# Squares of the norms added elementwise over channel tiles before TensorE sums them, and a new order of work around the first norm

## What was changed

Each norm has a number of channel tiles (`SUMMED`) whose squares are added elementwise into one tile `squared`, and only that tile is summed by TensorE; the remaining tiles go to TensorE one by one as before. For the first norm all eight tiles are added, on VectorE; for the second norm of layer 0, the first norm of layer 1 and the second norm of layer 1 the first six are added, on GpSimd; the final norm adds none. `square` has four buffers in place of two, and the tiles lie otherwise in SBUF. In the first stage the norm's squares, their sum and the spreading now come after the second pair of modulation units; the third and fourth pairs come behind the spreading, and the splits of the weights that stand between the channel tiles of that norm are placed anew.

```diff
+SQUARES = 4
+SUMMED = {"1 0": 8, "2 0": 6, "1 1": 6, "2 1": 6, "f": 0}
-FIRST_SPLITS = {0: 7, 2: 8, 4: 9, 6: 10}
+FIRST_SPLITS = {0: 6, 1: 7, 2: 8, 3: 9, 5: 10}
...
 # ScalarE
             def squares(kt, width):
-                if kt >= 2:
+                if kt >= SQUARES:
                     act.wait_ge(*t.next(square_used))
-                nc.scalar.activation(square[:, kt % 2, 0:width], h[:, kt, 0:width], ACT.Square).then_inc(square_ready, 1)
+                nc.scalar.activation(square[:, kt % SQUARES, 0:width], h[:, kt, 0:width], ACT.Square).then_inc(square_ready, 1)
...
             split_to(4)
-            for i in range(1, len(ADA_FIRST)):
-                if i < 3:
-                    if i == 1:
-                        act.wait_ge(tokens_loaded, 16)
-                    for kt in range(4 * i - 4, 4 * i):
-                        squares(kt, NT)
-                split_to(min(2 * i + 4, 5))
+            act.wait_ge(tokens_loaded, 16)
+            for kt in range(KT):
+                squares(kt, NT)
+            split_to(5)
...
 # VectorE
-            for i, cc in enumerate(ADA_FIRST[:3]):
-                split_to(min(2 * i + 3, 5))
-                ada_rows(i, cc)
-                if i:
-                    modulation(0, ADA_FIRST[i - 1], f"turn {ADA_FIRST[i - 1]}")
+            split_to(3)
+            ada_rows(0, ADA_FIRST[0])
+            split_to(4)
+            for kt in range(KT):
+                dve.wait_ge(*t.next(square_ready))
+                sq = square[:, kt % SQUARES, :]
+                if kt == 1:
+                    TTn(squared[:, :], square[:, 0, :], sq, ALU.add).then_inc(square_used, 2)
+                    dve.wait_ge(*t.next(square_used, 2))
+                elif kt:
+                    last = TTn(squared[:, :], squared[:, :], sq, ALU.add)
+                    if kt < KT - 1:
+                        last.then_inc(square_used, 1)
+                        dve.wait_ge(*t.next(square_used))
+                    else:
+                        last.then_inc(squares_summed, 1)
+            ada_rows(1, ADA_FIRST[1])
+            modulation(0, ADA_FIRST[0], f"turn {ADA_FIRST[0]}")
+            split_to(5)
+            modulation(0, ADA_FIRST[1], f"turn {ADA_FIRST[1]}")
             dve.wait_ge(tokens_loaded, 16)
 
             def first_chunks(kt):
                 if kt in FIRST_SPLITS:
                     split_to(FIRST_SPLITS[kt])
                 if kt == 0:
+                    ada_rows(2, ADA_FIRST[2])
+                if kt == 1:
+                    modulation(0, ADA_FIRST[2], f"turn {ADA_FIRST[2]}")
+                if kt == 2:
                     ada_rows(3, ADA_FIRST[3])
-                    modulation(0, ADA_FIRST[2], f"turn {ADA_FIRST[2]}")
-                if kt == 1:
                     modulation(0, ADA_FIRST[3], f"turn {ADA_FIRST[3]}")
...
 # TensorE
             def norm_sum(tag, kt, width):
-                if kt == 0:
+                n = SUMMED[tag]
+                if kt < n - 1:
+                    return
+                first = kt == max(n - 1, 0)
+                if first:
                     pe.wait_ge(*t.free(f"norm {tag}"))
-                pe.wait_ge(*t.next(square_ready))
+                if kt == n - 1:
+                    pe.wait_ge(*t.next(squares_summed))
+                    src = squared[:, :]
+                else:
+                    if first or kt == n:
+                        t.next(square_ready, n)
+                    pe.wait_ge(*t.next(square_ready))
+                    src = square[:, kt % SQUARES, :]
...
-            for i, cc in enumerate(ADA_FIRST):
-                rows(cc)
-                if i:
-                    turn_rows(i - 1, ADA_FIRST[i - 1])
-                if i in (1, 2):
-                    for kt in range(4 * i - 4, 4 * i):
-                        norm_sum("1 0", kt, NT)
-                    if i == 2:
-                        spread_rstd(NT)
-            turn_rows(3, ADA_FIRST[3])
+            rows(ADA_FIRST[0])
+            rows(ADA_FIRST[1])
+            turn_rows(0, ADA_FIRST[0])
+            norm_sum("1 0", KT - 1, NT)
+            turn_rows(1, ADA_FIRST[1])
+            spread_rstd(NT)
+            for i in (2, 3):
+                rows(ADA_FIRST[i])
+                turn_rows(i, ADA_FIRST[i])
...
 # GpSimd; called for "2 0" and "1 1" behind layer 0's kw products, for "2 1" behind layer 1's
+            def sum_squares(tag, width):
+                n = SUMMED[tag]
+                for kt in range(n):
+                    pool.wait_ge(*t.next(square_ready))
+                    sq = square[:, kt % SQUARES, 0:width]
+                    if kt == 1:
+                        TTp(squared[:, 0:width], square[:, 0, 0:width], sq, ALU.add).then_inc(square_used, 2)
+                        pool.wait_ge(*t.next(square_used, 2))
+                    elif kt:
+                        last = TTp(squared[:, 0:width], squared[:, 0:width], sq, ALU.add)
...
```

More of the change, by code:

```diff
@@ L353, in backbone @@
             sb = tensors(stack)
-            sb("buffers_of_norm", [P, 6, NT])
-            ada_row = sb("ada_row", [4, 2, 512])
+            sb("buffers_of_norm", [P, SQUARES, NT])
+            sb("sum_of_norm", [P, NT])
+            scaled = sb("scaled", [P, 2, NT])
+            ada_row_first = sb("ada_row_first", [4, 2, 512])
+        with ExitStack() as stack:
+            ada_row_later = tensors(stack)("ada_row_later", [4, 2, 512])
         with ExitStack() as stack:
             sb = tensors(stack)
-            square = sb("square", [P, 2, NT])
-            sb("unused_of_norm", [P, 2, NT])
-            scaled = sb("scaled", [P, 2, NT])
+            square = sb("square", [P, SQUARES, NT])
+            squared = sb("squared", [P, NT])
             result = sb("result", [P, KT, SEQ])
@@ L395, in backbone @@
             sb = tensors(stack)
-            sb("squares_of_norm", [P, 2, NT])
+            sb("squares_of_norm", [P, SQUARES + 1, NT])
             hid_hi = sb("hid_hi", [P, 8, NT], f32r)
@@ L439, in backbone @@
         mod_ready = sem("mod_ready")
-        square_ready, square_used = sem("square_ready"), sem("square_used")
+        square_ready, square_used, squares_summed = sem("square_ready"), sem("square_used"), sem("squares_summed")
         rstd_ready, rstd_spread = sem("rstd_ready"), sem("rstd_spread")
@@ L545, in chunk_earlier, with ada_row @@
             return kind[i] if i >= 0 else None
+        def ada_row(i):
+            return (ada_row_first if i < len(ADA_FIRST) else ada_row_later)[:, i % 2, :]
         def mod_col(l, j, kt, s):
@@ L645, in squares @@
             def squares(kt, width):
-                if kt >= 2:
+                if kt >= SQUARES:
                     act.wait_ge(*t.next(square_used))
-                nc.scalar.activation(square[:, kt % 2, 0:width], h[:, kt, 0:width], ACT.Square).then_inc(square_ready, 1)
+                nc.scalar.activation(square[:, kt % SQUARES, 0:width], h[:, kt, 0:width], ACT.Square).then_inc(square_ready, 1)
             def norm(tag, width, final=False):
-                act.wait_ge(*t.next(square_used))
+                act.wait_ge(*t.next(square_used, SQUARES - 1))
                 act.wait_ge(*t.full(f"norm {tag}"))
@@ L959, in ada_rows @@
                 dve.wait_ge(*t.full(name))
-                nc.vector.tensor_copy(ada_row[:, i % 2, :], bank_of(name)[0:4, :]).then_inc(read_of(name), 1)
+                nc.vector.tensor_copy(ada_row(i), bank_of(name)[0:4, :]).then_inc(read_of(name), 1)
             def modulation(l, cc, name, n=2):
@@ L1445, in norm_sum @@
             def norm_sum(tag, kt, width):
-                if kt == 0:
-                    pe.wait_ge(*t.free(f"norm {tag}"))
-                pe.wait_ge(*t.next(square_ready))
+                n = SUMMED[tag]
[3 more added lines that the diff above has]
+                if first:
+                    pe.wait_ge(*t.free(f"norm {tag}"))
+                if kt == n - 1:
[6 more added lines that the diff above has]
+                    src = square[:, kt % SQUARES, :]
                 for tt in range(width // P):
-                    ins = mm(bank_of(f"norm {tag}")[:, tt:tt + 1], square[:, kt % 2, tt * P:tt * P + P], ones[:, 0:1],
-                             start=kt == 0 and tt == 0, stop=kt == KT - 1 and tt == width // P - 1,
+                    ins = mm(bank_of(f"norm {tag}")[:, tt:tt + 1], src[:, tt * P:tt * P + P], ones[:, 0:1],
+                             start=first and tt == 0, stop=kt == KT - 1 and tt == width // P - 1,
                              skip_group_check=True)
-                if kt < KT - 1:
+                if kt == KT - 1:
+                    ins.then_inc(full_of(f"norm {tag}"), 1)
+                else:
                     ins.then_inc(square_used, 1)
-                else:
-                    ins.then_inc(full_of(f"norm {tag}"), 1)
+                if kt == KT - 1 and n == KT:
+                    t.next(square_ready, KT)
             def spread_rstd(width):
@@ L1488, in turn_rows @@
```

(16 more changed lines are left out.)

## The computation

```python
def rmsnorm(x, g):
    xf = x.astype(jnp.float32)
    y = xf * lax.rsqrt(jnp.mean(xf * xf, axis=-1, keepdims=True) + EPS)
    return (y * g.astype(jnp.float32)).astype(x.dtype)

for layer in range(DEPTH):                      # DEPTH = 2
    mod = s_lat @ w_ada[layer] + b_ada[layer]   # shifts, scales and gates; the same for the context
    u = modulate(rmsnorm(h, norm1_g[layer]), sh1, sc1)        # norm "1 l"
    ...                                                       # conv, mLSTM, output projection
    u2 = modulate(rmsnorm(h, norm2_g[layer]), sh2, sc2)       # norm "2 l"
    h = h + g2 * channel_mixer(layer, u2, ...)                # SwiGLU, then 8 experts
return rmsnorm(h, final_norm_g)                               # norm "f"
```

## The kernel as it stood

| what | value |
|---|---|
| time, median of 3 (lowest, highest) | 1836.34 us (1835.36, 1841.95) |
| the profiled execution: its time, its span | 1836.7 us, 1834.9 us |
| busy share of the span: TensorE matmul, VectorE, ScalarE, GpSimd | 94%, 73%, 53%, 1% |
| `whi`, ScalarE, 128x1024 (L624) | 712 instructions, mean 1057 ns |
| `wlo`, VectorE, 128x1024 (L908) | 712 instructions, mean 1222 ns |
| a square, ScalarE (L648) | 40 instructions, 397 to 631 ns, median 614 ns; the first starts at 24.2 us |
| a sum's matmul record (L1451) | 256 records, median 250 ns |
| a step of the scaling, VectorE, 128x256 (L1009, L1018) | 478 and 480 ns |
| granted clock of TensorE, share of full speed: 27 to 47 us, 47 to 75 us, 75 to 97 us | 0.65, 0.58, 1.00 |

### Its profile

One profiled execution on the slowest core, in us unless ns is written; L12 is line 12 of the kernel. 1 busy time (PEld: TensorE's weight loads), 2 busy tenths in 40 slices (PEclk: granted clock), 3 DMA queues, 4 the chain that ended last, 5 costly groups with the idle time before them and its releaser, 6 DMA issues.

```text
span 1834.9 us, 25782 instructions
## 1 busy us (share of the span) xinstructions
PE 1725.9 (94%) x8576; PEld 1417.1 (77%) x8576; DVE 1334.0 (73%) x1825; ACT 973.1 (53%) x1240; POOL 15.0 (1%) x20
## 2 busy tenths in 40 slices
PE   6689998989999998999887999999999999999997
PEld 3456887878888887888777887888878888878876
DVE  3566457567666653476465998999888989889987
ACT  4343235332222222352354777777777787777775
POOL 0000000000000000000100000000000000000000
PEclk7799999989999999989997999999999999999998
DMA  6356220326555553342230998989899999999995
GB/s 268 115 174 212 95 70 1 115 83 205 183 177 180 185 180 117 113 138 92 69 104 28 342 357 314 369 316 369 310 346 327 352 355 336 356 312 363 316 339 196
DMA packets 111231, 407.43 MB, mean 222 GB/s; under 512 B 12353, under 2 KB 12353, under 8 KB 111041
## 3 DMA queue, kind: packets, MB, share of 16 engines
q1 hardware_dynamic: 111168, 406.59, 63.1%
HBM read 405.49 MB, written 1.05 MB: 222 GB/s over the span
## 4 chain that ended last, share of the span: by engine, by line
PE 69%; DVE 10%; DMA 10%; issue 5%; ACT 5%; DVEq 1%; ACTq 0%; SPq 0%; POOL 0%
PE bank L1433 20%; PE bank L1435 19%; PE bank L1434 19%; DMA raw<-stream 10%; DVE wlo L908 6%; ACT whi L624 3%; PE bank L1834 2%; PE bank L1451 2%; PE bank L1478 1%; DVE h L1361 1%; PE bank L1500 1%; PE bank L1565 1%; PE bank L1922 1%; PE bank L1699 1%; ACT L624 0%
## 5 line engine op out<-in xcount | busy, mean ns | idle before, releaser
L624 ACT ACTIVATE whi<-raw 128x1024 fp32r<-128x1024 f32 x712 | 735.2, 1057 | 463.9 <-PE bank L1435 273.7
L908 DVE TENSOR_TENSOR wlo<-raw,whi 128x1024 fp32r<-128x1024 f32 x712 | 846.5, 1222 | 146.9 <-ACT whi L624 132.5
L1433 PE MATMUL bank<-whi,xe_hi 128*128 128x512 f32 (+1 forms) x768 | 294.3, 383 | 8.0 <-DVE wlo L908 8.0
L1433 PE MATMUL bank<-u_hi,whi 128*128 128x512 f32 (+1 forms) x672 | 253.2, 377 | 39.1 <-DVE wlo L908 19.1
L1435 PE MATMUL bank<-whi,xe_lo 128*128 128x512 f32 (+1 forms) x768 | 287.5, 374 | 0.0
L1434 PE MATMUL bank<-wlo,xe_hi 128*128 128x512 f32 (+1 forms) x768 | 286.5, 373 | 0.0
L1434 PE MATMUL bank<-u_lo,whi 128*128 128x512 f32 (+1 forms) x672 | 250.0, 372 | 0.0
L1435 PE MATMUL bank<-u_hi,wlo 128*128 128x512 f32 (+1 forms) x672 | 249.8, 372 | 0.0
L1433 PEld LDWEIGHTS bank<-u_hi,whi 128*128 128x128 f32 x672 | 131.1, 195 | 63.5 <-DVE wlo L908 26.1
L1433 PEld LDWEIGHTS bank<-whi,xe_hi 128*128 128x128 f32 x768 | 144.7, 188 | 43.3 <-DVE wlo L908 19.5
L1435 PEld LDWEIGHTS bank<-whi,xe_lo 128*128 128x128 f32 x768 | 144.4, 188 | 27.4
(11 more groups left out here) (229 smaller groups left out, 1934.7 us busy)
## 6 DMA issues: line engine op xcount, KB each, us to landing
raw<-stream SPq DMA_DIRECT2D x768, 512.0 KB, 5.7
h<-tokens SPq DMA_DIRECT2D x1, 2048.0 KB, 13.8
out<-result SPq DMA_DIRECT2D x2, 512.0 KB, 2.6
par<-params SPq DMA_DIRECT2D x1, 721.5 KB, 4.1
```

What stands on the lines that cost most here:

```text
L624: nc.scalar.activation(whi[n % SLOTS][:, c], raw[n % SLOTS][:, c], ACT.Copy).then_inc(hi_ready, 1)
L908: TTn(wlo[n % SLOTS][:, c], raw[n % SLOTS][:, c], whi[n % SLOTS][:, c].bitcast(f32), ALU.subtract).then_inc(lo_ready, 1)
L1433: mm(dst, a_hi, b_hi, start=start, stop=False)
```

## Measured

Change in run time: -1.0%.

The changed kernel takes 1820.36 us (median of 8 runs, 1814.64 to 1828.34), the kernel before in the same comparison 1841.85 us (8 runs, 1835.36 to 1843.42). The ratio is 0.9896, with a 95% interval of 0.9869 to 0.9922: about 19 us less, of 14 to 24. The profiled execution has a span of 1817.8 us against 1834.9 us. The kernel before came out slower in this comparison than in its first three runs (1841.85 against 1836.34 us), and the two medians lie 21.5 us apart; the gain is taken from the ratio, which compares the two kernels within this comparison.

What follows compares the result with a forecast made beforehand. It took TensorE's sums to lie on the chain of waits in all four changed norms. Gains of 11.5 + 7.4 + 1.8 = 20.7 us, less 1 for slowed VectorE, gave 1816.5 us, range 1812 to 1823.5.

Steps and rivals of the forecast that it cites:

- First stage: Layer 0's first norm up to the convolution: scaling 10 to 11 us earlier, first matmul at 58 to 60, 11.5 us gained.
- The one sum on TensorE: First norm: after VectorE's seven adds, a single TensorE sum of about 1 us precedes table load, root and spreading.
- the modulation pair that no longer runs ahead of the norm: Before the convolution: VectorE must wait for the deferred modulation pair of 6.16 us, which no longer hides ahead of the norm.
- After it TensorE runs without a gap, so this lasts.: Behind the convolution's first matmul: TensorE has no gap, so the 11.5 us gained in the first stage is kept.
- Later norms: Norms after the first, except the final: about 3.7 us gained for each of two at 512 tokens, 1.8 us at 256.
- the closing group at 512 tokens: Later norms: only a little of its 3.59 us goes, since residual and square of the last two tiles hold the sums.
- GpSimd needs about 1.04 us per add.: Later norms: five adds at about 1.04 us each, the last finishing during TensorE's last 11 us step; GpSimd otherwise idle.
- I take off 1 for adds that slow VectorE.: Where GpSimd and VectorE both run: 1 us deducted from the 20.7 us sum for adds slowing VectorE.

## Review

### Why the prediction came out right, and where a step of it was off

It forecast 1816.5 us (1812 to 1823.5) from a time of 1836.34 us; measured were 1820.36 us beside 1841.85 us, a ratio of 0.9896 (0.9869 to 0.9922). The forecast ratio, 1816.5 / 1836.34 = 0.9892, is inside the interval. The main cause of the gain: TensorE's sums of squares stood on the chain of waits, 9.9 us of them in the first stage, and in the later norms two early groups of 1.68 us each at 512 tokens and of 0.79 us each at 256. In the later norms these groups are gone, and the adds run on GpSimd, off the chain. In the first stage VectorE's adds (5.0 us) and one sum (1.84 us) stand in their place, and the new order takes one modulation pair of 6.16 us out of the stretch ahead of the scaling and puts it into one in which TensorE was idle. With both parts 20.4 us were gained by the time the routing was known (983.1 to 962.7 us). The first norm's part alone made the kernel about 11.4 us faster (ratio 0.9938, 0.9915 to 0.9962), the later norms' part alone about 6.6 us (0.9964, 0.9937 to 0.9991).

- **First stage, forecast 11.5 us.** The step had scaling start near 36 us instead of 46.93 and the convolution between 58 and 60 instead of 70.74. Measured: 36.71 and 58.53 us, so 12.2 us. VectorE's seven adds ran from 26.1 to 31.1 us, as forecast (25.9 to 31), at 0.67 to 0.69 us each where it had 0.6. Two of its terms were off and nearly cancelled, which is luck. The one sum on TensorE, put at about 1 us, took 1.84 us, with the clock at 0.50. And the forecast had VectorE wait for the modulation pair that no longer runs ahead of the norm, and so put the convolution at up to 60 us; it waited 0.59 us for that pair, and the stretch from scaling to convolution became 2.0 us shorter (21.82 us against 23.81), about the 1.8 us of the one channel tile less. With the new order in the first stage but TensorE summing all its tiles the convolution started 4.9 us earlier than before, with VectorE's adds but the old order 7.3 us; they sum to the 12.2, though at different clocks.
- **"After it TensorE runs without a gap, so this lasts."** It lasts: the lead over the kernel before is 12.21 us at the convolution and 12.23 us at layer 0's first product on GpSimd. The trace does have short gaps (TensorE was busy for 36.90 of the 40 us from 60 us on), but the kernel before has the same ones, 36.88 of 40 from 72 us on.
- **Later norms, forecast 3.7, 3.7 and 1.8 us.** Measured by how far the changed kernel is ahead of the kernel before at the root of each norm: 3.6, 3.5 and 2.0 us (12.23 to 15.83 to 19.30, and 19.29 to 21.27). The size held; one piece was slightly off. The forecast took 0.3 us from the closing group at 512 tokens, and nothing came: from the square of tile 6 to the root it takes 2.73 us before and 2.72 after, since residual and square of the last two tiles hold the sums.
- **"GpSimd needs about 1.04 us per add."** This term was mis-sized. The 128x512 adds that accumulate had a mean of 1.82 us and reached 2.40; the 1.04 us of the `kw` product did not carry over to an add of two full tiles. It cost nothing at 512 tokens, where the last add ends under an 11 us step of TensorE. At 256 tokens TensorE's sum at 942.63 us waited 0.44 us for GpSimd, but this cost nothing either: TensorE turned to the square of tile 6 0.47 us after that square began, and the root came 1.62 us after it began, in both kernels. With all eight tiles on GpSimd it came onto the path in full, 2.7, 2.3 and 1.7 us in the three norms.
- **"I take off 1 for adds that slow VectorE."** One subtraction beside the adds took 2.32 us in place of 1.22, off the chain of waits. What was in fact given back, 0.9 us, was something else that the forecast did not have: behind layer 1's second norm TensorE stayed at the lower clock for longer, and the lead fell from 21.27 to 20.4 us. That the two sizes agree is luck.
- **Nothing on the experts.** The forecast left them alone. The lead at the end of the traces is 17.2 us, 3.2 less than at the routing. The stage lasts 845 to 853 us in seven traces of it with the same instructions, and with only the first norm changed the gain measured over all runs (11.4 us) is the lead at the routing (11.5). So no loss there is shown.

### What to carry to other kernels

The sum of a tile of 512 tokens against a column of ones took TensorE 0.84 us here at full clock (1.68 us for two) and 1.84 us at 0.50; where such sums stand between the steps of a chain, add the tiles elementwise on an engine that waits, and give TensorE one. Leave the last tiles to TensorE: they wait for their producers anyway, and adds on another engine behind the last square are paid in full (6.7 us in all, for two more tiles in three norms). Price work on GpSimd by the same operation with the same operands beside the same neighbours, and price a norm at the head of a kernel by what the engines could do in the waits around it: here the new order alone was worth 4.9 of 12.2 us in its one trace.

### What the runs showed of the hardware that was not expected

GpSimd and VectorE held each other up here where both read two SBUF tiles. The changed kernel's adds on GpSimd in layer 0's second norm (min/median/max ns of the stretch, first and last start us), and VectorE beside them:

```profile
L1990 POOL TENSOR_TENSOR squared<-squared,square x1: 2401/2401/2401, 340.5 to 340.5; 128x512 f32<-128x512 f32 x1
L1990 POOL TENSOR_TENSOR squared<-squared,square x2: 1299/1850/2401, 340.5 to 343.0; 128x512 f32<-128x512 f32 x2
```

```profile
339.45 2.35 DVE L913 TENSOR_TENSOR wlo<-raw,whi 128x1024 fp32r<-128x1024 f32 x2
343.32 1.66 DVE L1056 SCALAR_TENSOR_TENSOR h<-bank,mod,h 128x256 f32<-128x256 f32 x4 [1.51 <-PE bank L1457]
```

The add at 340.5 us began inside VectorE's second subtraction, which ran until 341.8, and took 2.40 us, about the rest of the subtraction and then 1.1 us of its own. The add at 343.0 us ran beside the residual, which reads PSUM and one SBUF tile, and took 1.30 us. With VectorE idle (the kernel with eight tiles on GpSimd) it was 1.26 us. At 256 tokens the same: 0.73 us with VectorE idle, and 2.98 us for the add that began at 937.9 us under two subtractions in a row. The other way round, in layer 1's first norm:

```profile
L1990 POOL TENSOR_TENSOR squared<-squared,square x2: 1346/1748/2150, 742.0 to 743.4; 128x512 f32<-128x512 f32 x2
```

```profile
L913 DVE TENSOR_TENSOR wlo<-raw,whi x1: 2322/2322/2322, 742.1 to 742.1; 128x1024 fp32r<-128x1024 f32 x1
```

Here the add came first, at 742.0 us, and took 1.35 us; the subtraction that began 0.1 us later took 2.32 us, 1.1 more than its usual 1.22. The Trainium skill, page "SBUF — State Buffer", section "Who interferes with whom", states that a VectorE instruction with two SBUF inputs contends with a GpSimd instruction that reads SBUF, and that issue order decides who blocks. This trace agrees, in both orders, with the four durations above; and the residual, with one SBUF input, left GpSimd at 1.30 us.

With the new order in the first stage but without VectorE's adds there, TensorE was busy with the sums for all of the 14 us from 27 to 41 us, and its clock stayed at 0.50 of full speed throughout, at 1.2 GHz. Elsewhere the clock came back later with fewer sums. Behind layer 1's second norm, the windows of the kernel before and then of the changed one (stretch, its length, busy and count by engine, then clock, DMA share and GB/s):

```profile
969.00:972.00 3.00, 3.00 (x18) 2.57 (x17) 2.69 (x7) 1.59 (x4) 0.00 (x0) 0.57 0.00 0
972.00:974.00 2.00, 2.00 (x20) 1.76 (x19) 1.79 (x5) 1.06 (x3) 0.00 (x0) 1.00 0.00 0
```

```profile
947.00:951.00 4.00, 3.95 (x19) 3.32 (x20) 3.58 (x9) 2.04 (x4) 0.00 (x0) 0.50 0.02 4
951.00:953.00 2.00, 2.00 (x14) 1.67 (x13) 1.68 (x4) 1.07 (x3) 0.00 (x0) 0.62 0.00 0
```

Before, the clock was back at full speed from 972 us, 6.4 us after the root at 965.64; in the changed kernel it was still at 0.62 in the stretch that ends 8.6 us after the root at 944.37. This goes with the 0.9 us by which the lead shrank there, and the experiments' traces show the same division:

| kernel | later norms' squares | from the root to the number of passes known, us | clock from 6.4 to 8.4 us behind the root |
|---|---|---|---|
| before | TensorE sums all tiles | 17.5 | 1.00 |
| only the first norm changed | TensorE sums all tiles | 17.4 | 1.00 |
| changed | six tiles on GpSimd | 18.3 | 0.55 |
| first stage put back | six tiles on GpSimd | 18.3 | 0.58 |
| new order in the first stage, no adds there | six tiles on GpSimd | 18.3 | 0.60 |
| adds in the first stage, old order | six tiles on GpSimd | 18.3 | 0.56 |
| all eight on GpSimd | eight tiles on GpSimd | 18.6 | 0.50 |

Wherever GpSimd adds the squares of this norm, 0.8 to 1.1 us were lost behind it, whatever the first stage was. The clock also fell sooner there: over the first 3 us behind the root it was 0.92 and 0.90 in the two kernels with TensorE's own sums, 0.69 to 0.72 in the four with six tiles on GpSimd and 0.50 with eight. In the 7 us up to the root TensorE was busy for 6.67 us in the kernel before, 6.45 in the changed one and 4.11 with all eight tiles on GpSimd. That it is this idle time which moves the clock was not tested apart from the sums.
